# Expert tokens read from a DRAM table and turned on TensorE, in place of gather matmuls, in a two-layer trunk on one core

## What was changed

Each token has two of the eight experts. The kernel now works out two row numbers for each token (its first and its second choice; 256 rows of the DRAM table `xs` an expert, 128 for each round), writes the normalised tokens `xhat` to those rows with four indirect DMAs of GpSimd, and fetches the 128 rows of each expert from the second on with one DMA into one half of `xhat`. TensorE turns them with 8 transposes. The first expert is still gathered by matmuls. `pick`, its transposed form and the scatter matmuls stay. The table of 2048 rows is filled with zeros from `y_sb` during the dense layer. The unused loop parameter `it` is dropped everywhere (it was always 0).

```diff
-ROUTE_EXP, ROUTE_CHOSEN, ROUTE_STEPS = 5, 9, 17
+ROUTE_EXP, ROUTE_CHOSEN, ROUTE_STEPS, ROW_STEPS = 6, 11, 19, 29
+CONSTS = 5 * P + LOG + 4 * HD + 2 * EXPERTS
...
+def rows_of(e):
+
+    second, e = divmod(e, EXPERTS)
+    first = 2 * P * e + P * second
+    return slice(first, first + P)
...
+        y_sb = sb("y_sb", [P, D])
+        rows = sb("rows", [P, 256])
+        row_at = sb("row_at", [P, 2 * T], I32)
...
+        def row_index(t, k):
+            return bass.IndirectOffsetOnAxis(ap=row_at[:, k * T + t:k * T + t + 1], axis=0)
+
+        def fetches(e):
+
+            second, e = divmod(e, EXPERTS)
+            if not second:
+                return 16 * ((e + 1) // 2 if e % 2 else e // 2)
+            return 16 * (4 + (e + 1) // 2 if e % 2 else 3 + e // 2 + 1)
...
+                i = u - DENSE_U
+                if i == 0:
+                    sp.wait_ge(zero_rows, 1)
+                if 0 <= i < 2 * EXPERTS:
+                    sp.dma_start(xs[i * P:(i + 1) * P, :], y_sb[:, :]).then_inc(xs_zeroed, 16)
...
+            route.by(nc.vector.tensor_copy(best_rep[:, :, 0:1], r_top[:, :, 0:1]))
...
+            def pick_tokens(e):
+
+                if e:
+                    dve.wait_ge(gathered, 2)
+                    dve.wait_ge(block_turned, TURNED + e)
+                col = slice(e % EXPERTS, e % EXPERTS + 1)
...
+            def name_choices():
+
+                for t in range(T):
+                    route.by(nc.vector.match_replace(best_out[:, t, :], best_rep[:, t, :], r_in[:, t, :], -TAKEN))
+                dve.wait_ge(route_step, route.n)
+                link(nc.vector.tensor_scalar(choice[:, 0, :].rearrange("p (t n) -> p t n", t=T), best_out[:, :, 0:EXPERTS],
+                                             -TAKEN / 2, None, ALU.is_gt))
+                link(nc.vector.tensor_tensor(choice[:, 1, :], chosen.rearrange("p t n -> p (t n)"), choice[:, 0, :], ALU.subtract))
+
+            def value_rows():
+
+                link(nc.vector.tensor_tensor(row_values.rearrange("p (t n) -> p t n", t=T), slot, row_base, ALU.add))
+
+            def sum_rows():
+
+                for k in range(2):
+                    link(nc.vector.tensor_tensor(row_product, row_values, choice[:, k, :], ALU.mult))
+                    link(nc.vector.tensor_reduce(row_sums[:, k, :], row_product.rearrange("p (v n) -> p v n", n=EXPERTS),
+                                                 AX_X, ALU.add))
+                link(nc.vector.tensor_copy(row_at[:, :], row_sums.rearrange("p k n -> p (k n)")))
+                assert route.n == ROW_STEPS
+
+            def tokens_out(e, buf):
                 for c in range(KC):
...
+                    if e == 0 and b == 2:
+                        name_choices()
+                    if e == 0 and b == 3:
+                        value_rows()
...
+                    if e == 0 and b == 3:
+                        sum_rows()
...
+            nc.gpsimd.memset(y_sb[:, :], 0.0).then_inc(zero_rows, 1)
...
+            def store_tokens():
+
+                pool.wait_ge(xhat_made, T)
+                pool.wait_ge(xs_zeroed, 16 * 2 * EXPERTS)
+                pool.wait_ge(route_step, ROW_STEPS)
+                for t in range(T):
+                    for k in range(2):
+                        pool.indirect_dma_start(xs[:, :], row_index(t, k), xhat[:, t, :], None).then_inc(xs_stored, 16)
+                pool.wait_ge(xs_stored, 64)
+                pool.wait_ge(gathered, 2)
+
+            def fetch_tokens(e):
+                second, i = divmod(e, EXPERTS)
+                if i > 2 or second:
+
+                    pool.wait_ge(gathered, 2 * (e - 1))
+                pool.dma_start(xhat[:, e % 2, :], xs[rows_of(e), :]).then_inc(fetched[e % 2], 16)
+
+            def experts(second):
+                e0 = EXPERTS * second
+                if second:
+                    fetch_tokens(e0)
+                fetch_tokens(e0 + 1)
+                fetch_tokens(e0 + 2)
+                for e in range(3, EXPERTS):
+                    fetch_tokens(e0 + e)
+
+            store_tokens()
+            experts(0)
+            with pool.If(pool.value_load(flag[0:1, 0:1], min_val=0, max_val=1) > 0):
+                experts(1)
...
-            def gather(it, e):
-
-                pe.wait_ge(pick_made, it * 2 * (T + 1) + (T + 1) * (e + 1))
-                if e >= 1:
-                    pe.wait_ge(added, it * 8 + 4 * e)
+            def gather(e):
+
+                pe.wait_ge(pick_made, T)
                 for c in range(KC):
                     for t in range(T):
...
+            def turn_tokens(e):
+
+                pe.wait_ge(fetched[e % 2], fetches(e))
+                if e:
+                    pe.wait_ge(added, 4 * (e + (e == EXPERTS)))
+                for c in range(KC):
+                    mm = pe.transpose(ps[:, 6 + c // 4, (c % 4) * P:(c % 4 + 1) * P], xhat[:, e % 2, c * P:(c + 1) * P], ident)
+                    if c % 4 == 3:
+                        mm.then_inc(gathered, 1)
...
+            def turn_pick(e):
+
+                pe.wait_ge(hid_lo_made, (FB + FB * e + PICKS_TURN - 1))
+                pe.wait_ge(pick_made, (T + 1) * (e + 1))
...
-                        gather(it, e + 1)
+                        turn_tokens(e + 1)
...
-                gather(0, e0)
+                if second:
+                    turn_tokens(e0)
+                else:
+                    gather(e0)
...
+    e = np.arange(EXPERTS)
+    row_base = np.tile(2.0 * P * e - 1.0, (P, T))
...
+    xs = nc.dram_tensor("xs", (2 * P * EXPERTS, D), F32, kind="Internal").ap()
```

More of the change, by code:

```diff
@@ L148, in by, with trunk @@
         return self.n
-def trunk(nc, x, pre_stream, moe_stream, gain_cols, final_norm, b_f, consts, out):
+def trunk(nc, x, pre_stream, moe_stream, gain_cols, final_norm, b_f, consts, xs, out):
     with ExitStack() as ctx:
@@ L211, in trunk @@
         sin = cst[:, 5 * P + LOG + 2 * HD:5 * P + LOG + 4 * HD].rearrange("p (t n) -> p t n", t=T)
+        row_base = cst[:, CONSTS - 2 * EXPERTS:CONSTS].rearrange("p (t n) -> p t n", t=T)
+        row_values = rows[:, 0:16]
+        row_product = rows[:, 80:96]
+        best_rep = rows[:, 160:176].rearrange("p (t n) -> p t n", t=T)
+        best_out = rows[:, 176:204].rearrange("p (t n) -> p t n", t=T)
+        choice = rows[:, 204:236].rearrange("p (k n) -> p k n", k=2)
+        row_sums = rows[:, 236:240].rearrange("p (k n) -> p k n", k=2)
         by_column = sb("by_column", [P, 2 * SEQ])
@@ L270, in trunk @@
         shifted = sem("shifted")
+        zero_rows, xs_zeroed, xs_stored = sem("zero_rows"), sem("xs_zeroed"), sem("xs_stored")
+        fetched = [sem(f"fetched{i}") for i in range(2)]
         h_final, gain_landed, out_made, stored = sem("h_final"), sem("gain_landed"), sem("out_made"), sem("stored")
@@ L356, in block_ready, with moe_used @@
                 eng.wait_ge(used, units_of(b)[-1] + 1)
-        def moe_used(eng, it, m):
-            eng.wait_ge(used, it * (2 * FFN_UNITS) + (PRE + m + 1))
+        def moe_used(eng, m):
+            eng.wait_ge(used, PRE + m + 1)
         def units_of(b):
@@ L640, in _, with hi_moe @@
                 use(units_of(b)[-1])
-            def hi_moe(it, m):
+            def hi_moe(m):
                 s = m % RING
                 _, n = raw_slot(PRE + m)
-                act.wait_ge(landed[s], it * (16 * 2 * FFN_UNITS // RING) + 16 * n)
-                moe_used(act, it, m - SPLIT)
+                act.wait_ge(landed[s], 16 * n)
+                moe_used(act, m - SPLIT)
                 nc.scalar.activation(w_hi[:, (PRE + m) % SPLIT, :], raw_at(s, UNIT), ACT.Copy).then_inc(hi_made, 1)
-            def tokens_out(it, e, buf):
+            def tokens_out(e, buf):
                 for c in range(KC):
                     if c % 4 == 0:
-                        act.wait_ge(gathered, it * 4 + (2 * e + c // 4 + 1))
+                        act.wait_ge(gathered, (2 * e + c // 4 + 1))
                     nc.scalar.activation(x_hi[:, c, buf * P:(buf + 1) * P],
@@ L658, in tokens_out, with silu_moe, hid_moe @@
                                          scale=gains[:, 4 * KC + c:4 * KC + c + 1]).then_inc(token_hi, 1)
-            def silu_moe(it, n):
-                moe_used(act, it, expert_unit(n, "gate_up", 1))
-                act.wait_ge(hid_done, it * (2 * FB) + (T * FB + n - 1))
+            def silu_moe(n):
+                moe_used(act, expert_unit(n, "gate_up", 1))
+                act.wait_ge(hid_done, (T * FB + n - 1))
                 nc.scalar.activation(silu[:, n % 2, :], ps[:, 2 + n % 2, 0:256], ACT.Silu).then_inc(silu_done, 1)
-            def hid_moe(it, n):
-                act.wait_ge(hid_turned, it * (2 * FB) + (FB + n + 1))
-                moe_used(act, it, 3 * (n - 2) + 4)
+            def hid_moe(n):
+                act.wait_ge(hid_turned, (FB + n + 1))
+                moe_used(act, 3 * (n - 2) + 4)
                 nc.scalar.activation(hid_hi[:, n % 2, :, 0:P],
@@ L671, in hid_moe, with split_behind, expert, y_out_of_psum @@
```

(197 more changed lines are left out.)

24 lines of the change are left out of this document (7 added, 17 removed).

## The computation

```python
D_MODEL, SEQ, D_FF, N_EXPERTS, TOP_K = 1024, 256, 2816, 8, 2

def swiglu(x, w_gate_up, w_down):
    gu = x @ w_gate_up
    g, u = jnp.split(gu, 2, axis=-1)
    return (jax.nn.silu(g) * u) @ w_down

def moe_swiglu(x, w_router, w_gate_up, w_down):
    logits = (x @ w_router).astype(jnp.float32)
    top_vals, top_idx = lax.top_k(logits, TOP_K)
    gates = jax.nn.softmax(top_vals, axis=-1)
    combine = jnp.sum(jax.nn.one_hot(top_idx, N_EXPERTS, dtype=jnp.float32)
                      * gates[..., None], axis=-2).astype(x.dtype)
    out = jnp.zeros_like(x)
    for e in range(N_EXPERTS):
        out = out + combine[..., e:e + 1] * swiglu(x, w_gate_up[e], w_down[e])
    return out
```

## The kernel as it stood

| what | value |
| --- | --- |
| median of 3 runs | 1330.62 us (1330.07 to 1331.22) |
| profiled execution | 1331.36 us, span 1329.6 us |
| TensorE matmuls busy | 1271.1 us, 96% of the span |
| VectorE busy | 975.3 us, 73% |
| ScalarE busy | 840.7 us, 63% |
| GpSimd busy | 209.0 us, 16% |
| DMA | 351.90 MB, mean 265 GB/s |
| share of the chain that ended last | PE 86%, DVE 7%, ACT 4%, DMA 1% |

### One profiled run, no edit

How to read it: one execution, slowest core, us unless ns; L and a number is a source line. 1 busy time by engine, 2 the same in 40 slices (tenths; PEclk the granted TensorE clock), 3 DMA queues, 4 the chain that set the end, 5 groups by cost and what they waited for, 6 DMA issues and landing times.

```text
span 1329.6 us, 17012 instructions
## 1 busy us (share of the span) xinstructions
PE 1271.1 (96%) x6104; PEld 1051.2 (79%) x6104; DVE 975.3 (73%) x1167; ACT 840.7 (63%) x964; POOL 209.0 (16%) x94
## 2 busy tenths in 40 slices
PE   7998999999999898999999999999999999999994
PEld 6787788888787776888888888888888888888883
DVE  5686653333543657889989989989989989989884
ACT  6446564444566546767767767767767767767673
POOL 5561255555434010000000000000000000000000
PEclk9999999999999998999999999999999999999997
DMA  7352345555434037989989989989989989989961
GB/s 272 138 168 86 127 182 187 186 185 185 151 134 160 29 123 293 363 318 366 344 334 358 356 334 370 350 318 366 359 316 374 354 319 370 352 321 372 355 263 49
DMA packets 49489, 351.90 MB, mean 265 GB/s; under 512 B 5872, under 2 KB 6144, under 8 KB 7040
## 3 DMA queue, kind: packets, MB, share of 16 engines
q1 hardware_dynamic: 49376, 350.80, 70.7%
q10 hardware_dynamic: 32, 0.02, 0.0%
HBM read 349.73 MB, written 1.05 MB: 264 GB/s over the span
## 4 chain that ended last, share of the span: by engine, by line
PE 86%; DVE 7%; ACT 4%; issue 2%; DMA 1%; DVEq 0%; SPq 0%; ACTq 0%
PE ps L1212 26%; PE ps L1214 26%; PE ps L1213 26%; DVE w_lo L1025 2%; PE ps L1466 2%; PE ps L1490 1%; DVE x_lo L1052 1%; ACT w_hi L649 1%; DVE scratch L910 1%; ACT scratch L575 1%; PE ps L1526 1%; PE ps L1331 1%; DVE x_lo L766 1%; PE ps L1527 1%; PE ps L1294 1%
## 5 line engine op out<-in xcount | busy, mean ns | idle before, releaser
L1025 DVE TENSOR_TENSOR w_lo<-raw,w_hi 128x2048 fp32r<-128x2048 f32 x261 | 591.5, 2289 | 73.0 <-ACT w_hi L649 66.5
L649 ACT ACTIVATE w_hi<-raw 128x2048 fp32r<-128x2048 f32 x261 | 491.1, 1915 | 0.0
L1212 PE MATMUL ps<-w_hi,x_hi 128*128 128x512 f32 x1152 | 460.4, 400 | 7.2 <-DVE w_lo L1025 5.6
L1214 PE MATMUL ps<-w_hi,x_lo 128*128 128x512 f32 x1152 | 450.7, 391 | 0.0
L1213 PE MATMUL ps<-w_lo,x_hi 128*128 128x512 f32 x1152 | 450.0, 391 | 0.0
L1212 PEld LDWEIGHTS ps<-w_hi,x_hi 128*128 128x128 f32 x1152 | 216.8, 188 | 51.3 <-DVE w_lo L1025 7.2
L1214 PEld LDWEIGHTS ps<-w_hi,x_lo 128*128 128x128 f32 x1152 | 216.6, 188 | 46.1
L1213 PEld LDWEIGHTS ps<-w_lo,x_hi 128*128 128x128 f32 x1152 | 217.1, 188 | 41.8
L739 DVE TENSOR_TENSOR w_lo<-raw,w_hi 128x1408 fp32r<-128x1408 f32 (+3 forms) x73 | 137.1, 1886 | 110.4 <-ACT w_hi L433 110.4
L1161 POOL TENSOR_TENSOR w_lo<-raw,w_hi 128x640 fp32r<-128x640 f32 (+2 forms) x70 | 173.5, 2481 | 263.1 <-ACT w_hi L433 263.1
L1212 PE MATMUL ps<-w_hi,hid_hi 128*128 128x512 f32 x440 | 171.4, 390 | 0.9 <-DVE hid_lo L1065 0.9
(11 more groups left out here) (168 smaller groups left out, 840.4 us busy)
## 6 DMA issues: line engine op xcount, KB each, us to landing
raw<-moe_stream SPq DMA_DIRECT2D x264, 1024.0 KB, 6.0
raw<-pre_stream SPq DMA_DIRECT2D x67, 1024.0 KB, 4.9
h<-x SPq DMA_DIRECT2D x1, 1024.0 KB, 5.1
out<-xhat SPq DMA_DIRECT2D x2, 512.0 KB, 2.7
cst<-consts SPq DMA_DIRECT2D x1, 576.0 KB, 9.0
raw<-final_norm SPq DMA_DIRECT2D x1, 512.0 KB, 4.1
raw<-pre_stream SPq DMA_DIRECT2D x1, 288.0 KB, 5.9
cst<-consts SPq DMA_DIRECT2D x1, 64.0 KB, 2.0
```

What stands on the lines that cost most here:

```text
L649: nc.scalar.activation(w_hi[:, (PRE + m) % SPLIT, :], raw_at(s, UNIT), ACT.Copy).then_inc(hi_made, 1)
L1025: nc.vector.tensor_tensor(w_lo[:, i, :], raw_at(s, UNIT), w_hi[:, i, :].bitcast(F32), ALU.subtract).then_inc(lo_made_dve, 1)
L1212: pe.matmul(dst, xh, wh, start=first, stop=False)
L1214: return pe.matmul(dst, xl, wh, start=False, stop=last)
```

## Measured

Run time stayed within half a per cent, down by 0.48%.

The kernel takes 1324.65 us (median of 7 runs, 1322.18 to 1327.62) against 1331.05 us before (7 runs): a ratio of 0.9952, 95% interval 0.9938 to 0.9966. It is faster by 6.4 us, less than half of the 15 us forecast, and lies outside the range of 1311 to 1323.

What follows compares the result with a forecast made beforehand. The prediction took TensorE to bound the experts from 530 us on. From 1330.6 us, -18 for the gathers, +2 for new waits and +1 for VectorE's small steps gave about 1315.5 us, between 1311 and 1323.

Steps and rivals of the forecast that it cites:

- TensorE sets the pace, and a gather gives way to eight transposes for 2.6 us an expert: Experts from 530 us on: TensorE is the limit; transposes take 0.9 us against 3.48, in seven experts: -18 us.
- VectorE would hand back 0.3 us of wait an expert, and 1 us for its small steps on row numbers: New waits after each turn, +2 us in all; about ten dependent small steps in the first expert, +1 us.
- The fetches would just fit beside the weight stream: Each fetch adds 0.5 MB to an expert's 34.6 MB, needing 358 GB/s, where 350 made a DMA share of 0.91.
- The indirect stores would be made early in the first expert, with no wait on them expected: Four stores, 2 MB, early in the first expert; no wait expected and no time for them in the sum.
- The strongest way to the other side: Stores land after the first turn needs them or drain the weight ring, each fetch again: near 1336 us; slower 0.09.
- the repeats: Each fetch of an expert's rows causes the same delay again, for 3 us an expert.
- the drained ring: Row stores, competing with a stream at 0.91 of the DMA engines, drain the weight ring; 3 us an expert.
- The chance of a loss: The prediction's chance that the changed kernel is slower than before: 0.09, against faster 0.87 and within 0.2% 0.04.
- the main rival: Follow-up theory, no chance given: added bytes cost wherever they stand, taking DMA engines from weights; early row numbers leave 1320 to 1325.

## Afterwards

### Why the prediction was wrong

The forecast was 1315.5 us; the change took 1324.65 us against 1331.05 us before.

The main cause of the shortfall is a wait of 9.4 us in front of the first turn of fetched tokens, and 2.2 us at half clock behind it. The row numbers are ready only at 551 us, in the fourth block of the first expert. Four indirect stores and a fetch then take 31.1 us, to 582.87 us, and TensorE stood at the turn from 573.47 us. With the row numbers worked out 25 us earlier, and nothing else changed, the wait is gone and the kernel took 1313.38 us; with their last steps moved one block later the wait is 16.8 us and the kernel took 1332.06 us (one run).

Step by step:

- **TensorE sets the pace, and a gather gives way to eight transposes for 2.6 us an expert.** Right. The block of eight took 0.80 us against 3.48 us, and the distance between experts fell from 99.77 to 97.11 us, seven times: -18.7 us against the -18 forecast.
- **VectorE would hand back 0.3 us of wait an expert, and 1 us for its small steps on row numbers.** Both were given too much. Its idle time behind the gather fell from 2.95 to 0.25 us, so the reserve was just enough; the wait for `w_lo` behind each turn stayed at 0.8 us, and TensorE came to the first turn at 573.47 us, exactly as before. From its first gather to that turn TensorE took 63.10 us with the small steps and 62.93 before, so they cost at most 0.2 us there.
- **The fetches would just fit beside the weight stream.** Right: the DMA share rose from 0.91 to 0.96 at 365 GB/s, and the six later turns have no wait, as each of these fetches was issued about an expert ahead. The added fetches cost nothing that shows: 2.66 us an expert were kept, and the turn itself saves 2.68.
- **The indirect stores would be made early in the first expert, with no wait on them expected.** This is the step that failed. It took the stores by their bytes, 2 MB in a stream, and never laid their end against the turn that needs them. The start could be read from the trace of the kernel before: the end of the fourth block of the first expert, about 550 us, with the need at 573.5 us, gave 22 us for a chain of which no part was priced. The trace after has the prices: 6.7 us from the first issue to the first byte, 15.0 us for the 2 MB at a third of the DMA engines beside the weight stream, 1.0 us to the last landing, 0.3 us to the next issue, 8.1 us for the fetch. The four issues of 2.1 to 5.0 us of GpSimd each did not set the pace, as the stores landed 3.7 to 3.8 us apart whatever the distance of their issues. With only two of the stores the wait was 2.5 us and the kernel took 1316.96 us (one run).
- **The strongest way to the other side was late row stores**, given as 1336 us with every fetch adding 3 us as well. The late store was the real event, in the first expert only; the repeats and the drained ring did not come. The chance of a loss was not the matter: the likelier case between, a wait of some 10 us once, had no place in the sum.

The Trainium skill, page "DMA: Bandwidth & Descriptors", section "Anatomy of one DMA — SWDGE (gpsimd) path", fits such a DMA as about 2.0 us plus bytes / 436e3; worked out from it, an estimate for the fetch of 0.5 MB is 3.2 us. The trace disagrees for this place: 8.08 us from issue to landing, beside a weight stream that, with it, filled the DMA engines to 1.0; without the stores the same fetch took 5.9 us. Four stores and a fetch, each at that estimate, make 16 us in a row, again an estimate, and would have ended in time, so the measurement decides.

The Trainium skill, page "DMA: Bandwidth & Descriptors", section "Rules for kernel authors", advises to issue a DMA early, compute, and wait on its semaphore late. The runs agree: issued an expert ahead, six fetches cost no wait, and with the first chain started 25 us earlier the wait and the slow clock were gone, 11.3 us by the medians.

The added traffic, as a load on the weight stream, was the main rival. Without any indirect store the kernel took 1312.25 us, 1.1 us below the kernel that makes them all in time, with overlapping intervals. The 8 MB of zeros in the dense stage did not move anything either: the gather of the first expert starts at 510.37 us, before at 510.54. Traffic counts in another way: the weight stream holds two thirds of the DMA engines while the stores move, and so makes the chain long. Left nearly alone, the queue of GpSimd's DMAs moved 365 GB/s with fetches; beside the weights it moved 143 GB/s with fetches and 133 with stores.

Open is what fills the time from the first issue to the first byte. It was 6.4 to 6.7 us in the four kernels with stores, while the weights took between 78% and 94% of the DMA engines, so no run shows that the load sets it. Open too is why one of the issues took 5.0 us, where the others took 1.9 to 2.7. It did no harm: from first issue to last landing it was 22.7 us with it, and 22.5 us in the kernel with its row numbers one block later, where no issue took over 2.5 us.

### What to carry to other kernels

When compute is moved into a round trip through DRAM, price the round trip as a chain with a deadline: when its input is ready, the time to the first byte, the bytes at the share of the DMA engines that the other streams of that stage leave, the landing, the fetch, and the first instruction that needs it. The steady state can be right to a tenth of a microsecond while the first pass, which has no lead, eats most of the gain. Moving ten tiny steps ahead into idle gaps of VectorE was worth 11.3 us here, more than the whole change had brought without it.

### What was not expected of the hardware

- Indirect stores of 128 rows of 4 KB kept GpSimd for 1.9 to 5.0 us each and moved no byte for the first 6.4 to 6.7 us. Beside the weight stream their queue then got a third of the DMA engines (32.4% against 68.6%), and they landed 3.7 to 4.2 us apart, 9.1 to 14.9 us after their issues; four in a row took 21 to 23 us.
- A wait of only 2.5 us sufficed for the granted clock to drop to half: a window of 2 us behind it shows 0.51, and the eight transposes took 1.97 us in place of 1.04. The step back cost 1.6 us there (98.73 us to the next turn, against 97.13), 2.2 us behind the wait of 9.4 us and 1.7 us behind that of 16.8 us (98.87 against 97.12), so here the price did not grow with the length of the wait. The Trainium skill, page "Advanced Engine Details and Errata", section "Clock Domains", has the array's clock gated to 1.2 GHz when idle; these windows agree.
- With the DMA engines at a share of 1.0 the core moved 419 GB/s from 532 to 582 us in the kernel with early row numbers, and TensorE was busy for all 50 us: eight slots of 1 MB covered it.
